# Experts served in order of load with a capacity for each place, and gate and router products on four column groups

**Trace summary.** How to read it: one execution, slowest core, us unless ns; L and a number is a source line. 1 busy time by engine, 2 the same in 40 slices (tenths; PEclk the granted TensorE clock), 3 DMA queues, 4 the chain that set the end, 5 groups by cost and what they waited for, 6 DMA issues and landing times.

```text
span 2609.7 us, 55289 instructions
## 1 busy us (share of the span) xinstructions
PE 2437.1 (93%) x24630; PEld 1857.7 (71%) x24630; DVE 1168.6 (45%) x2025; ACT 522.4 (20%) x1012; POOL 212.4 (8%) x142
## 2 busy tenths in 40 slices
PE   6999889999999989996989898989899999999995
PEld 3667566677776756764777777776789778977893
DVE  4534677654456246664667666737300000000013
ACT  3101221200000020002555555531200000000001
POOL 0001250000000000001222222220100000000000
PEclk9999999999999999997999999999999999999998
DMA  8751114322122112320000000003466566666564
GB/s 353 278 194 32 49 66 185 145 68 78 65 74 85 52 63 79 125 98 35 24 23 13 16 24 24 23 23 147 154 225 210 208 223 215 212 216 223 195 259 160
DMA packets 54847, 322.46 MB, mean 124 GB/s; under 512 B 8417, under 2 KB 12913, under 8 KB 23921
## 3 DMA queue, kind: packets, MB, share of 16 engines
q1 hardware_dynamic: 41824, 281.32, 29.9%
q10 hardware_dynamic: 9360, 21.25, 2.2%
q0 software_dynamic: 3456, 16.78, 1.7%
HBM read 289.95 MB, written 29.37 MB: 122 GB/s over the span
## 4 chain that ended last, share of the span: by engine, by line
PE 84%; DVE 9%; ACT 4%; issue 2%; DMA 2%; SPq 0%; POOL 0%; DVEq 0%; ACTq 0%; POOLq 0%
PE PS L1011 37%; PE PS L1667 18%; PE PS L1691 6%; PE PS L1692 3%; PE PS L1273 2%; PE PS L1341 1%; PE PS L974 1%; PE PS L1396 1%; PE PS L1465 1%; PE PS L678 1%; PE PS L1380 1%; DMA arena<-in_k 1%; PE PS L1108 1%; PE PS L1367 1%; PE PS L1449 1%
## 5 line engine op out<-in xcount | busy, mean ns | idle before, releaser
L1011 PE MATMUL PS<-arena,ring 128*128 128x320 f32 x2680 | 741.8, 435 | 18.9 <-DVE arena L2615 13.5
L1011 PEld LDWEIGHTS PS<-arena,ring 128*128 128x128 f32 x2680 | 508.8, 191 | 239.4 <-issue 17.5
L1667 PE MATMUL PS<-arena,ring 128*128 128x192 f32 x2816 | 462.7, 328 | 3.9 <-issue 3.9
L1667 PEld LDWEIGHTS PS<-arena,ring 128*128 128x128 f32 x2816 | 460.4, 191 | 6.8 <-issue 6.8
L2927 DVE TENSOR_TENSOR arena<-arena,PS 128x192 f32<-128x192 f32 x88 | 31.2, 355 | 429.8 <-ACT arena L2108 429.8
L1691 PE MATMUL PS<-ring,arena 128*128 128x512 f32 (+1 forms) x384 | 154.6, 559 | 0.0
L1011 PE MATMUL PS<-arena 128*128 128x320 f32 x536 | 151.1, 432 | 0.0
L1011 PEld LDWEIGHTS PS<-arena 128*128 128x128 f32 x536 | 101.8, 190 | 42.4
L1691 PEld LDWEIGHTS PS<-ring,arena 128*128 128x128 f32 x384 | 71.7, 190 | 73.6 <-issue 72.0
L2108 ACT ACTIVATE arena<-PS 128x192 f32<-128x192 f32 x88 | 29.1, 331 | 420.6 <-PE PS L1667 420.6
L913 POOL TENSOR_TENSOR arena<-arena,const 128x512 f32<-128x512 f32 (+1 forms) x24 | 22.0, 940 | 1057.4 <-DVE arena L2729 753.7
(11 more groups left out here) (366 smaller groups left out, 3053.9 us busy)
## 6 DMA issues: line engine op xcount, KB each, us to landing
ring<-in_k SPq DMA_DIRECT2D x145, 1024.0 KB, 4.9
arena<-in_k SPq DMA_DIRECT2D x47, 1024.0 KB, 11.3
ring<-in_exd SPq DMA_DIRECT2D x32, 1408.0 KB, 5.9
ring<-in_ffd SPq DMA_DIRECT2D x8, 1408.0 KB, 6.2
rkv_s<-arena ACTq DMA_DIRECT2D x24, 320.0 KB, 4.3
expert_rows<-arena POOLq DMA_DIRECT2D x4, 1536.0 KB, 10.4
x<-in_x SPq DMA_DIRECT2D x2, 2560.0 KB, 9.7
expert_rows<-arena ACTq DMA_DIRECT2D x8, 512.0 KB, 2.6
```

The costliest lines, as they stand in the source:

```text
L1011: m = pe.matmul(out, lhs[:, k], rhs[:, k], start=k == 0, stop=k == count - 1)
L1667: m = pe.matmul(PS[:, k % 4, t * CAP:(t + 1) * CAP], w[:, kt, t * P:(t + 1) * P], xe[:, kt], start=kt == 0, stop=kt == KT - 1)
```

**Old kernel.**

| what | before |
|---|---|
| time, median of 3 runs | 2611.6 us (2610.05 to 2612.54) |
| the profiled execution, its time | 2611.45 us |
| its span in the profile | 2609.7 us |
| TensorE matmul busy | 2437.1 us (93%) |
| VectorE, ScalarE, GpSimd busy | 1168.6, 522.4, 212.4 us |
| chain that ended last, TensorE's share | 84% |
| chain, line of `one_of_seven` (L1011) | 37% |
| chain, lines of the experts (L1667, L1691, L1692) | 18%, 6%, 3% |
| memory read, written | 289.95 MB, 29.37 MB |

**Reference program.**

```python
def mlstm_mixer(h, w_in, b_in, ...):
    z = h @ w_in + b_in
    q, k, v, o, gi, gf = jnp.split(z, cuts, axis=-1)      # gi, gf: 2 directions x 8 heads
    ...
def moe_swiglu(h, w_router, b_router, w_gu, w_down):
    logits = hf @ w_router + b_router
    top_logit, top_idx = lax.top_k(logits, 2)
    top_w = jax.nn.softmax(top_logit, axis=-1)
    ...
    for e in range(8):
        out = out + combine[:, e:e + 1] * swiglu(hf, w_gu[e], w_down[e])
```

**Change tried.** The experts are sorted by their number of rows. The program has eight places with fixed capacities of 144, 192, 184, 180, 172, 168, 160 and 152 rows; place 0 takes the lightest expert, and places 1 to 7 the others from the heaviest down. Each place reads its expert's number from memory into a register, and the weights are fetched from an address that is worked out from it; so the first weights are fetched after the routing is known, where before they were fetched ahead of it. The loops over experts are unrolled. Places with 32 rows or fewer beyond 128 do their `rest` in four column groups of 128 columns. The gates leave the input projection: 12 slabs go through the seven products, and the gates are done in plain products on four column groups, whose sums a second product with a constant adds up. The router's logits use four column groups in the same way.

```diff
+SLOT_CAPS = (144, 192, 184, 180, 172, 168, 160, 152)
+SLOT_RANK = (7, 0, 1, 2, 3, 4, 5, 6)
+REST_GROUPS = tuple(4 if _c - P <= 32 else 2 for _c in SLOT_CAPS)
...
             def in_load(k):
-                sp.dma_start(ring[:, k % RING, 0:W8], k8[48 + k]).then_inc(slab_ready[k % RING], 16)
+                w = W8 if k else KT * 32
+                sp.dma_start(ring[:, k % RING, 0:w], k8[48 + k][:, 0:w]).then_inc(slab_ready[k % RING], 16)
...
-            with sp.Fori(0, NE) as e:
+            sp.wait_ge(routes_ready, 1)
+            for e in range(NE):
+                expert = sp.value_load(rows_i[0:1, 2 * CH + 1 + e:2 * CH + 2 + e], min_val=0, max_val=NE - 1)
                 for k in range(per):
...
-                        src = k8[bass.ds(e * ET + (105 + k), 1)].rearrange("a p n -> p (a n)")
+                        src = k8[bass.ds(expert * ET + (105 + k), 1)].rearrange("a p n -> p (a n)")
...
+            def gate_products():
+                slab_wait(pe, IN0)
+                for kt in range(KT):
+                    q = kt % 4
+                    for part, cols in enumerate((LO, HI)):
+                        m = pe.matmul(PS[32 * q:32 * q + 32, 6 + part, 0:HT], gates_in(IN0)[:, kt], hn[:, kt, cols], start=kt < 4, stop=kt > 3)
+                gates_pe.done(m, "parts")
+            def gate_spread():
...
+                for part, cols in enumerate((LO, HI)):
+                    m = pe.matmul(PS[:, 6 + part, 0:HT], cst("gate_rows"), gate_parts[:, cols], start=True, stop=True)
...
-            for k in range(IN_SLABS):
+            for k in range(1, IN_SLABS):
                 in_slab(k)
...
+                rows = slice(32 * (kt % 4), 32 * (kt % 4) + 32)
                 for lo, hi in HALVES:
-                    m = pe.matmul(psf[0:NE, lo:hi], wrouter[:, kt, :], hn2[:, kt, lo:hi], start=kt == 0, stop=kt == KT - 1)
+                    m = pe.matmul(psf[rows, lo:hi], wrouter[:, kt, :], hn2[:, kt, lo:hi], start=kt < 4, stop=kt > 3)
...
-                                m = pe.matmul(PS[:, k % 4, t * CAP:(t + 1) * CAP], w[:, kt, t * P:(t + 1) * P], xe[:, kt],
+                                m = pe.matmul(PS[:, k % 4, t * CAP:t * CAP + cap], w[:, kt, t * P:(t + 1) * P], xe[:, kt, 0:cap],
...
-                        rest = lambda f, q: pe.matmul(PS[64 * q:64 * q + 64, b, 0:256], hide[:, f, P:CAP], down_part(slots, f, 256 * q, 256), start=f == 0, stop=f == ET - 1)
+                        def rest(f, half):
+                            for g in range(half * groups // 2, (half + 1) * groups // 2):
+                                at_p = g * P // groups
+                                m = pe.matmul(PS[at_p:at_p + cap - P, b, 0:width], hide[:, f, P:cap], down_part(slots, f, width * g, width),
+                                              start=f == 0, stop=f == ET - 1)
...
-                gate_up(0, True)
-                with pe.Fori(1, NE) as e:
+                gate_up(0)
+                for e in range(1, NE):
                     turn(e)
-                    down(e, -1)
-                    gate_up(e, False)
-                down(NE - 1, 0)
+                    down(e - 1)
+                    gate_up(e)
+                down(NE - 1)
...
+            link(dve.scalar_tensor_tensor(out=load_key, in0=PS[:, 1, 0:NE], scalar=float(NE), in1=code, op0=ALU.mult, op1=ALU.add))
+            link(dve.tensor_tensor(larger, load_key.unsqueeze(1).to_broadcast([P, NE, NE]), load_key.unsqueeze(2).to_broadcast([P, NE, NE]), ALU.is_gt))
+            link(dve.tensor_reduce(load_key, larger, AX.X, ALU.add))
+            link(dve.tensor_tensor(in_slot, load_key.unsqueeze(2).to_broadcast([P, NE, NE]), slot_ranks.unsqueeze(1).to_broadcast([P, NE, NE]), ALU.is_equal))
...
+            link(dve.tensor_tensor(slot_over, by_slot[:, 0], slot_caps, ALU.is_gt))
+            link(dve.tensor_reduce(chosen[:, 0:1], slot_over, AX.X, ALU.max))
...
+            dve.sem_inc(routes_ready, 1)
```

More of the change, by code:

```diff
@@ L54 @@
 CAP = 192
+SLOT_CAPS = (144, 192, 184, 180, 172, 168, 160, 152)
+SLOT_RANK = (7, 0, 1, 2, 3, 4, 5, 6)
+SLOT_ROW = tuple(sum(SLOT_CAPS[:_s]) for _s in range(NE + 1))
+REST_GROUPS = tuple(4 if _c - P <= 32 else 2 for _c in SLOT_CAPS)
+YO_STORED = tuple(3 * 16 + sum(16 * (1 + _g) for _g in REST_GROUPS[:_s]) for _s in range(NE + 1))
 RING = 3
@@ L538, in build @@
         states_out = sem("states_out")
[L539 removed]
+        logits_pe, logits_copied, comb_ready = Steps(sem("logits_pe"), ["rows", "full"]), sem("logits_copied"), sem("comb_ready")
         hid_ready = sem("hid_ready")
@@ L727, in _ @@
             sp.wait_ge(ada_slab1_ready[0], 32)
-            for k in range(RING):
+            for k in (1, 0, 2):
                 in_load(k)
@@ L1585, in _ @@
                 token_major(n)
-            pe.wait_ge(hnt_ready, 2 * CH)
-            pe.wait_ge(placed, 1)
+            n0 = slab_n["pe"]
+            pe.wait_ge(routes_ready, 1)
             late_columns(11)
[L1589 to L1598, removed]
@@ L1599, in _, with gate_up, turn, down @@
-            n0 = slab_n["pe"]
-            pe.wait_ge(ada_done, len(GROUPS))
-            pe.wait_ge(routes_ready, 1)
             dense = pe.value_load(rows_i[0:1, 2 * CH:2 * CH + 1], min_val=0, max_val=1)
-            with pe.If(dense):
+            with pe.If(1 - dense):
                 pe.wait_ge(hnt_ready, 2 * CH)
+                pe.wait_ge(placed, 1)
+                for i in range(4):
+                    for t in range(2):
+                        kt = 2 * i + t
+                        for c in range(CH):
+                            m = pe.matmul(PS[:, (1, 2, 6, 7)[i], t * 256:t * 256 + SLOT_CAPS[0]], hnt[:, c, kt * P:(kt + 1) * P], place[:, c, 0:SLOT_CAPS[0]],
+                                          start=c == 0, stop=c == CH - 1)
+                    m.then_inc(xg_t, 1)
+                    if i == 0:
+                        pe.wait_ge(ada_done, len(GROUPS))
+                        pe.transpose(PS[0:2 * KT, 3, 0:P], mods[:, 1, 5].rearrange("p kt s -> p (kt s)"), cst("ident")).then_inc(xg_t, 1)
+                def gate_up(e):
+                    first, cap = e == 0, SLOT_CAPS[e]
+                    for k in range(ET):
+                        slot = (n0 + k) % RING
+                        pe.wait_ge(slab_ready[slot], e * 80 + 16 * ((n0 + k) // RING + 1))
+                        w = ring[:, slot, 0:KT * 256].rearrange("p (kt n) -> p kt n", kt=KT)
+                        pe.wait_ge(pair_used, e * ET + (max(k - 3, 0) + 1))
+                        if k == 0 and not first:
+                            pe.wait_ge(turned_dve, e)
+                            pe.wait_ge(turned_act, e * 2)
+                        for t in range(2):
+                            for kt in range(KT):
+                                if first and k == 0 and t == 0 and kt % 2 == 0:
+                                    pe.wait_ge(xe_dve if kt % 4 else xe_act, kt // 4 + 1)
+                                m = pe.matmul(PS[:, k % 4, t * CAP:t * CAP + cap], w[:, kt, t * P:(t + 1) * P], xe[:, kt, 0:cap],
+                                              start=kt == 0, stop=kt == KT - 1)
+                            m.then_inc(tiles_done, 1)
+                def turn(e):
+                    pe.wait_ge(xg_in, e * 48)
+                    pe.wait_ge(pair_used, e * ET + (9 - ET))
+                    for n, b in enumerate(TURN_BANKS):
+                        if n == 1:
+                            pe.wait_ge(yo_act, e * 2)
+                        if n == 2:
+                            pe.wait_ge(yo_dve, e * 2)
+                        for q in range(4):
+                            src = xg[:, 0, (4 * n + q) * P:(4 * n + q + 1) * P] if n < 2 else xg[:, 1, q * P:(q + 1) * P]
+                            m = pe.transpose(PS[:, b, q * P:(q + 1) * P], src, cst("ident"))
+                        m.then_inc(turn_t, 1)
+                def down(e):
+                    ahead, cap, groups = 0, SLOT_CAPS[e], REST_GROUPS[e]
+                    width = 512 // groups
+                    at = lambda k: n0 + ET + k
+                    for h in range(2):
+                        a, b = ROWS_BANK[h], REST_BANK[h]
+                        slots = [at(2 * h) % RING, at(2 * h + 1) % RING]
+                        rows = lambda f, c0, n: pe.matmul(PS[:, a, c0:c0 + n], hide[:, f, 0:P], down_part(slots, f, c0, n), start=f == 0, stop=f == ET - 1)
+                        def rest(f, half):
[3 more added lines that the diff above has]
+                                              start=f == 0, stop=f == ET - 1)
+                            return m
+                        for part in range(2):
+                            n = at(2 * h + part)
+                            pe.wait_ge(slab_ready[n % RING], e * 80 + (16 * (n // RING + 1) + ahead * 80))
+                            if part == 0 and h == 0:
+                                pe.wait_ge(yo_act, e * 2 + (2 * ahead + 1))
```

(156 more changed lines are left out.)

348 lines of the change are left out of this document (137 added, 211 removed).

**Effect.** Change in run time: -2.7%.

The changed kernel takes 2542.27 us (median of four runs, 2537.55 to 2544.22) against 2611.93 us for the kernel before beside it: a ratio of 0.9732 with a 95% interval of 0.9715 to 0.9749. The profiled execution took 2541.94 us, with a span of 2540.1 us.

The account below looks back on a forecast made before the run. The prediction held that TensorE alone bounds the experts. Its terms, in us, were 55 gate and up, 3 picking, 9 `rest`, 7 gates, 2 logits, less 4 for sorting and late weights: 72 saved, giving 2540 us, range 2518 to 2564.

Parts of the forecast that it names:

- TensorE bounds the experts, so columns taken there come off the end: In the experts, TensorE was held busy 500 of 500 us and the DMA engines 0.61, so fewer columns shorten the kernel.
- Gate and up, 55 us forecast: In gate and up, 184 fewer columns times 352 instructions at 0.856 ns a column were to save 55 us.
- whether a floor lies above 144 columns: In gate and up, weight loads might set a floor; narrowing was expected to pay down to 144 columns, about 124 ns.
- The `rest`, 9 us forecast: Three places' `rest`, 9.9 us for each expert, goes to four column groups; counted as 9 us saved.
- twice as many short ones may not halve: In the `rest`, halved columns would save 5 us a place, but four-group products of 256 columns still need 60 ns apiece.
- The gates, 7 us net forecast: In the input projection, plain gate products costing about 8 us replace a 15.5 us slab of seven products, net 7 us.
- four instructions in a row on one group: In the plain gate products, this order lets little overlap, so with the spreading they cost about 8 us.
- The logits, 2 us forecast: In the router's logits, four column groups, with little overlap as in the gates, were to save 2 of 8.2 us.
- Sorting and late weights, 4 us charged: VectorE's sorting steps and first weights fetched only after routing were together charged 4 us against the gain.
- TensorE's picking product hides most of that: After the routing, the picking product was to cover most of the sorting and late first weights, leaving 4 us charged.
- their 262 GB/s against the 353 of the opening: A light expert uses a 1 MB slab in about 4 us, hence 262 GB/s, under the 353 seen.

**Why the prediction was right, and where it erred.**

The forecast was 2540 us; 2542.27 us were measured. The main cause is the one named: gate and up products with fewer moving columns. Two kernels that differ in the capacities alone, both with two column groups for every `rest`, took 2594.86 us with 192 rows in every place and 2550.66 us with the eight capacities: 44.2 us, of the 69.7 that the whole change gave. With 192 rows in every place the kernel took 0.9955 of the time before, and its expert stage (first gate and up product to first output transposes) lasted 701.3 us, against 702.5 before the change and 650.9 after it.

- **TensorE bounds the experts, so columns taken there come off the end: right for the most part.** 66.7 us less of its work there (52.4 in gate and up, 14.3 in the `rest`) shortened the stage by 51.5 us; the rest of it went into waits that are named below.
- **Gate and up, 55 us forecast: right, 52.4 us measured.** The question was whether a floor lies above 144 columns. In the steady part of the first place a slab of 32 instructions at 144 columns took 3.92 us, 122.5 ns each, where 124 were forecast; at 192 columns it is 164 ns. No floor shows down to 144, although products of 128 columns elsewhere went every 126 ns.
- **The `rest`, 9 us forecast: mis-sized, 14.3 us measured.** The step that failed is "twice as many short ones may not halve". They nearly halved, from 9.9 to 5.2 us for each of the three places: about 30 ns an instruction. The forecast's own figure, 60 ns for 256 columns in four groups, would have said so, taken by the column. With two groups put back, and the capacities kept, the kernel took 2550.66 us, and the `rest` 79.2 us of TensorE again.
- **The gates, 7 us net forecast: mis-sized, 11.7 us measured.** The step that failed is that "four instructions in a row on one group" leave little overlap, so that the gates cost 8 us. They cost 3.6: 2.4 for the 32 products, of 437 ns each, and 1.2 for spreading the sums. Groups work side by side even when each gets four in a row: the 32 took 75 ns apiece, where the seven products' instructions of as many columns on the full array take 277. The Trainium skill states in "TensorEngine Tiling (Array Packing)", section "Tiling Modes", that different tiles can load weights and multiply in parallel. This trace agrees, by those 75 ns.
- **The logits, 2 us forecast, 1.5 measured, for another reason.** The stretch shrank from 8.77 to 7.26 us, while ScalarE's normalisation that feeds it tile by tile takes 7.29 us. So the likely limit is the supply and not the order of the groups; no run isolates it.
- **Sorting and late weights, 4 us charged: the step that failed most.** The forecast held that "TensorE's picking product hides most of that". Of the sorting that held but for about 1 us: the router stage became 7.5 us shorter, by the 1.5 of the logits, 3.1 of the picking product and a stop of 3.9 us that went, less this 1 us. But the late weights cost at a place the forecast did not look at. The forecast held their 262 GB/s against the 353 of the opening and left out the scatter of token rows, which shares the DMA engines with them: in its 28.2 us, where it had lasted 17.9 before, the weights got 5.85 MB, 207 GB/s, though TensorE's own stop held some of them back; ScalarE waits for the scatter before its first Silu; and TensorE, four banks ahead, waited 8.9 us for ScalarE. Waits for weights add 5.3 us in the expert stage (14.2 us of waits in all, where the stage before had none after its first product), and the tail 2.4 us, since the last place issues four stores instead of two before the final gathers can start; with two column groups put back everywhere the tail was as short as before, 31.5 us. With ScalarE's wait moved behind the eighth pair of slabs, and nothing else changed, the kernel took 2535.09 us against 2542.49 on the same chip: those 7.4 us (6.1 in the expert stage of the profiled executions) were lost to the order of ScalarE's work.
- **A stop that the forecast did not name, 3.9 us gained.** Before the change TensorE stood still for 3.9 us ahead of the first gate and up product, and the profile shows nothing that it waited for. The branch that chooses `dense` stood there, between the picking product and the first slab; the changed kernel takes it ahead of the picking product. With 192 rows in every place and the branch as changed the stop was gone too. No run moves the branch alone, so the cause is not shown.

So the number came out well partly because errors cancelled: the `rest` and the gates gave 10 us more than forecast and the stop that went 3.9 more, while the waits, the tail and the sorting cost 17.6 us where 4 were charged. The total was near by luck, as neither side of that balance was forecast. What slows the scatter is shown only in part: with the first three slabs fetched ahead from a fixed address (expert 0's, whichever expert came first) it took 23.6 us with 2.73 MB of weights beside it, against 28.2 with 5.85 MB and 17.9 with none; but with 192 rows in every place it took 22.6 with 3.38 MB, so bytes alone do not set it. Whether holding back all weights until the scatter is done would end sooner was not tried.

**What to carry to other kernels.**

Where TensorE bounds a loop and the moving columns are rows padded to a capacity, each padded column costs its full time (here some 0.85 ns an instruction, from 192 columns down to 144), so sort the groups and give each place its own capacity. When a prefetch becomes dependent on a result that was just computed, look at what else the DMA engines do at that moment, and at which engine stands still behind that other transfer: the bill arrives there. Work on narrow column groups can be priced as if the groups ran side by side, even where the program gives one group several instructions in a row: here that would have priced both the `rest` and the gates rightly.

**What the runs showed of the hardware.**

- Four column groups of 128 moving columns took about 30 ns an instruction (5.2 us for 176), two groups of 256 columns 112.5 ns (9.9 us for 88); with 320 columns and four in a row on one group, 75 ns (2.4 us for 32). In the seven products of 320 columns on the full array it is 277 ns.
- A scatter of 5.24 MB nearly filled the DMA engines by itself: share 0.92 and 364 GB/s in its middle before the change. With weights beside it they moved 395 GB/s on average, and the scatter took 10 us longer. The Trainium skill states in "DMA: Bandwidth & Descriptors", section "Issuing engines are not separate DMA queues", that DMAs started by different engines run on the same 16 DMA engines and interleave. This trace agrees: share 0.96 to 1.02, with GpSimd's scatter and SyncE's weights in flight together.
- After TensorE's wait of 8.9 us the granted clock was 0.50, the lower level, for the first 4 us, and a slab took 7.06 us instead of 3.92. So the wait cost some 3 us more than its length; where the wait was taken away, the clock stayed at 1.00. After shorter stops it was much the same: 3.9 us in the kernel before (0.50, the first slab 3.3 us longer than the next), 4.05 us with three slabs fetched ahead (0.50, 2.7 us longer).
